# Odd layer of a two-block transformer: attention in four groups of heads, interleaved with the projections and with part of the output projection

### Which function is being tuned?

```python
def _odd_mixer(h, hc, w_in, w_out, q_g, k_g, rel_bias, ctx_out):
    W = NA_HEADS * HEAD_DIM

    def split(t):
        Bt, Lt = t.shape[0], t.shape[1]
        q = _rms(t[..., :W].reshape(Bt, Lt, NA_HEADS, HEAD_DIM), q_g)
        k = _rms(t[..., W:2 * W].reshape(Bt, Lt, NA_HEADS, HEAD_DIM), k_g)
        v = t[..., 2 * W:].reshape(Bt, Lt, NA_HEADS, HEAD_DIM)
        return q, k, v

    q, k, v = split(h @ w_in)
    qc, kc, vc = split(hc @ w_in)
    o = _neighbourhood_attention(q, k, v, kc, vc, rel_bias) @ w_out
...
# in second_block, for the odd (last) layer
        h = _rms(x, norm1_g[i]) * (1.0 + sc1) + sh1
        hc = _rms(y, norm1_g[i]) * (1.0 + csc1) + csh1
...
        x = x + g1 * o
        h = _rms(x, norm2_g[i]) * (1.0 + sc2) + sh2
        x = x + g2 * _swiglu(h, ffn_w_gate[i], ffn_w_up[i], ffn_w_down[i])
```

### Which lines change?

The panels are taken in another order: q, k and v of a group of four heads, then those of the next group. K and V of a group are in buffers of which there are two. While the projections of group g run, the pairs of group g-1 run as a background generator, one stage (scores, weights, each half of the transposes, output) in about three dense steps. The pairs of the last group run behind the first six of eight input chunks of the output projection, for all eight output chunks; the last two input chunks are a panel and a pass of their own, with the residual and the squares, so that there are 16 residual additions in place of 8. The context rows' norm is put behind the first k tiles, one row in three steps, instead of in one piece behind the first q tiles. The head norm has a scale 8 steps and a turn 14 steps behind its tile, and more buffers. Both fences go. The outputs of the first six chunks of heads are first copied to the place of q, and split once all projections are done.

```diff
-    for q in range(12):
-        add((("oqkv", q), 1), 2048, lambda i, q=q: kcols(i["od_w_in_2"][0], np.arange(q * 256, q * 256 + 256)))
+    for g in range(4):
+        for q in (g, 4 + g, 8 + g):
+            add((("oqkv", q), 1), 2048, lambda i, q=q: kcols(i["od_w_in_2"][0], np.arange(q * 256, q * 256 + 256)))
     for q in range(4):
-        add((("oo", q), 1), 2048, lambda i, q=q: kcols(i["od_w_out_2"][0], np.arange(q * 256, q * 256 + 256)))
+        add((("oo", 0, q), 1), 6 * 256, lambda i, q=q: kcols(i["od_w_out_2"][0][:6 * P], np.arange(q * 256, q * 256 + 256)))
+    add((("oo", 1, 0), 1), 2048, lambda i: kcols(i["od_w_out_2"][0][6 * P:], np.arange(D)))
     ffn(1)
...
+                    if grid:
+                        rc = []
+
+                        def ctx_row(k):
+                            if k == 0:
+                                rc.append(spread(1, d1))
+                            rows(1, k, k + 1, rc[0])
+                        rs_t[:] = [None, None]
+                        return hs, ctx_row
...
-                def __init__(self):
+                def __init__(self, ring, lags=None, u=U, uq=UQ):
+                    self.ring, self.lags, self.U, self.UQ = ring, lags, u, uq
                     self.n = 0
                     self.row = []
-                    self.u_free, self.q_free = [[], [], []], [[], []]
-
-                def push(self, b, t, tile, nh, g_row, rope, place_, query):
+                    self.u_free, self.q_free = [[] for _ in u], [[] for _ in uq]
+
+                def push(self, b, t, tile, nh, g_row, rope, place_, query, soon=False):
                     x = Rec(b=b, t=t, tile=tile, nh=nh, g=g_row, rope=rope, place=place_, n=self.n, query=query)
                     self.n += 1
                     self.squares(x)
+                    if self.lags:
+                        if soon:
+                            return x
+                        later(turns, self.lags[0], lambda: self.scale(x))
+                        later(turns, self.lags[1], lambda: self.turn(x))
+                        return
...
-            def tm_bank(p, i, h_ks, width=256):
-                b = FR.next()
-                b.free_too = []
+            def tm_bank(p, i, h_ks, ring, width=256):
+                b = ring.next()
+                b.free_too, free, b.free = [], b.free, None
                 for k in range(8):
                     t = dense(b.ap[:, 0:width], HH[:, k, i * P:i * P + P], HL[:, k, i * P:i * P + P],
                               p.h[:, k, 0:width], p.l[:, k, 0:width], k == 0, k == 7, k == 7, [h_ks[i >= 4][k]],
-                              *((p.w, b.free) if k == 0 else ()))
+                              *((p.w, free) if k == 0 else ()))
+                    step()
...
+                h_ks, ctx_row = norm(1, 1, True, True)
+                at_norm = now()
                 QT = buf("oqt", [P, 8, S], M0)
+                KT = [buf(f"okt{i}", [P, 2, 768], M0 + 26624 + 1536 * i) for i in range(2)]
+                VX = [buf(f"ovx{i}", [P, 4, 256], M0 + 4096 + 1024 * i) for i in range(2)]
+                VC = [buf(f"ovc{i}", [P, 2, 256], M0 + 6144 + 512 * i) for i in range(2)]
+                OH = buf("oh", [P, 8, S], M0 + 14336, F32R)
                 OL = buf("ol", [P, 8, S], M0 + 18432, F32R)
+                E = buf("oe", [P, 13, 256], M0 + 29696)
+                PB = [buf(f"opb{i}", [P, 1024], M0 + 12288 + 1024 * i) for i in range(2)] + [LT[0][:, :]]
+                PTB = [[buf(f"opt{i}{g}", [P, 512], M0 + w) for g, w in enumerate(ws)] for i, ws in enumerate(((7168, 7680), (33024, 34848)))]
+                ring, SB, OB, TR = Ring([banks[1], banks[2], banks[0]]), banks[4:6], banks[7], Ring([banks[6], banks[3]])
                 s_e = [sem(f"s_e{i}") for i in range(4)]
+                e_free, zero_t = [at_norm] * 4, [None]
 
                 def load_bias(h):
                     e_ = E[:, 3 * (h % 4):3 * (h % 4) + 3, :].rearrange("p v n -> p (v n)")
                     add("load", dst=e_, src=relb[h], sem=s_e[h % 4], free=e_free[h % 4])
 
+                pb_free, pt_free = [[], [], []], [[], []]
+                q_t, k_t, v_t, group_out = [None] * 4, [None] * 4, [None] * 4, [None] * 4
+                groups, o_ks, plain = [0], [None] * 8, [None] * 8
+
+                def pair(n):
+                    g4, c, i, j, jt = n // 8, n // 4, n % 4, n % 3, n % 2
+                    y, x = g4 % 2, c % 2
+                    halves = [slice(g * 64, g * 64 + 64) for g in range(2)]
+                    kt = KT[y][:, x, :]
+                    near = [(0, kt[:, i * P:i * P + 256])] if i < 3 else [(0, kt[:, 384:512]), (P, kt[:, 0:P])]
+                    keys = near + [(256, kt[:, 512:768])]
+                    z = {}
+
+                    def s1():
+                        v = [3 * ((2 * c + g) % 4) + (0, 1, 1, 2)[i] for g in range(2)]
+                        z["r"] = stat(2)
+                        u = add("pair_scores", p=[PB[j][:, g * 512:g * 512 + 512] for g in range(2)], s=[b.ap for b in SB],
+                                groups=[[(b.ap[:, o_:o_ + k.shape[-1]], QT[pp, c, i * P:i * P + P], k[pp, :])
+                                         for o_, k in keys for b, pp in zip(SB, halves)]],
+                                plus=[E[:, a::12 - a, :] for a in v], least=[3e38] * 2, nb=stat(2), sum=z["r"], es=None, sink=None,
+                                came=[q_t[g4], k_t[g4]], plus_t=[zero_t[0]] + [(s_e[h % 4], 16 * (h // 4 + 1)) for h in (2 * c, 2 * c + 1)],
+                                free=SB[0].free + SB[1].free, p_free=pb_free[j])
+                        for b in SB:
+                            b.free = [DVE(u)]
+                        z["a"] = ACT_(u)
+                        if i == 3:
+                            for h in (2 * c + 4, 2 * c + 5):
+                                if h < 16:
+                                    e_free[h % 4] = [DVE(u)]
+                                    load_bias(h)
+
+                    def weigh():
+                        z["e"] = DVE(add("pair_weights", r=z["r"], es=None, zz=None, inv=stat(2),
+                                         p=[PB[j][:, g * 512:g * 512 + 512] for g in range(2)], came=z["a"]))
+                        z["t"] = []
+
+                    def turn(g):
+                        b = TR.next()
+                        t = turn_blocks(b, [PB[j][:, k * P:k * P + P] for k in range(4 * g, 4 * g + 4)], [z["e"]])
+                        b.free = [evac(PTB[jt][g], b.ap, [t], free=pt_free[jt])]
+                        z["t"] += b.free
+                        pb_free[j] = [t]
+
+                    def out_():
+                        o4 = OB.ap[:, i * P:i * P + P]
+                        u = add("pair_out", out=[o4[pp, :] for pp in halves], p=PTB[jt], n=4, came=z["t"] + [v_t[g4]],
+                                v=[[V_[:, k, h * 64:h * 64 + 64] for V_, k in ((VX[y], i), (VX[y], (i + 1) % 4), (VC[y], 0), (VC[y], 1))]
+                                   for h in (2 * x, 2 * x + 1)], free=OB.free if i == 0 else [])
+                        pt_free[jt] = [PE(u)]
+                        if i == 3:
+                            if c < 6:
+                                plain[c] = evac(QT[:, c, :], OB.ap, [PE(u)])
+                                OB.free = [plain[c]]
+                            else:
+                                o_ks[c] = split(OB.ap, OH[:, c, :], OL[:, c, :], [PE(u)])
+                                OB.free = [o_ks[c]]
+                            if x:
+                                group_out[g4] = PE(u)
+                    return weigh, s1, out_, lambda: turn(0), lambda: turn(1)
+
+                def heads_part():
+                    fly, n = [None] * 4, 0
+                    while n < 32 or any(fly):
+                        new = n < 32 and n // 8 < groups[0]
+                        fly = [pair(n) if new else None] + fly[:3]
+                        n += new
+                        if not any(fly):
+                            yield
+                        for stage, age in ((0, 1), (1, 0), (2, 3), (3, 2), (4, 2)):
+                            if fly[age]:
+                                fly[age][stage]()
+                                yield
+
+                hd = Heads(TR, (8, 14), U[:2] + [LT[1][:, a:a + 256] for a in (0, 512)], UQ + [LT[1][:, 256:512]])
+
+                def old(g):
+                    while g >= 2 and group_out[g - 2] is None:
+                        bg()
+                    return [group_out[g - 2]] if g >= 2 else []
+
+                def place_q(g, i):
+                    at_ = [(448, 0, 64), (0, 64, P)] if i == 0 else [(i * P - 64, 0, P)]
+
+                    def place_(b2, t2):
+                        src = b2.ap[:, 0:256].rearrange("p (a n) -> p a n", a=2)
+                        for n0, a0, a1 in at_:
+                            q_t[g] = evac(QT[:, 2 * g:2 * g + 2, n0:n0 + a1 - a0], src[:, :, a0:a1], [t2], scale=Q("odq"))
```

(108 more changed lines are left out.)

7 lines of the change are left out of this document (removed).

### Where does the old version spend its time?

One profiled execution on the slowest core, in us unless ns is written; L12 is line 12 of the kernel. 1 busy time (PEld: TensorE's weight loads), 2 busy tenths in 40 slices (PEclk: granted clock), 3 DMA queues, 4 the chain that ended last, 5 costly groups with the idle time before them and its releaser, 6 DMA issues.

```text
span 3822.7 us, 49297 instructions
## 1 busy us (share of the span) xinstructions
PE 3616.7 (95%) x19450; PEld 2891.8 (76%) x19450; DVE 2053.1 (54%) x3673; ACT 1433.0 (37%) x2219; POOL 162.5 (4%) x270
## 2 busy tenths in 40 slices
PE   8889999999999899999999989899999989899999
PEld 6666677787776666778777866788888889677887
DVE  4645657777756466577884545532222442654333
ACT  3445643443234456434332344321212242643222
POOL 0000000000000000000001100100000131000000
PEclk9999999999999899999999889999999999999999
DMA  4111234334431212334343100011121111212322
GB/s 171 62 72 50 78 120 142 124 112 164 167 111 51 72 66 73 122 139 144 132 166 130 65 23 6 32 58 65 62 74 48 59 66 56 70 53 72 105 94 83
DMA packets 65944, 339.97 MB, mean 89 GB/s; under 512 B 6832, under 2 KB 8368, under 8 KB 39984
## 3 DMA queue, kind: packets, MB, share of 16 engines
q1 hardware_dynamic: 65712, 336.82, 24.9%
HBM read 328.40 MB, written 8.39 MB: 88 GB/s over the span
## 4 chain that ended last, share of the span: by engine, by line
PE 73%; DVE 16%; ACT 7%; issue 2%; DMA 1%; POOL 0%; DVEq 0%; ACTq 0%; SPq 0%; POOLq 0%
PE ps L1799 22%; PE ps L1800 21%; PE ps L1801 21%; DVE wl L2063 4%; PE ps L1788 3%; PE ps L1935 3%; DVE junk L2108 2%; PE ps L1808 2%; ACT wh L1954 2%; DVE ha L2071 1%; DVE tt L2071 1%; DVE hl L2071 1%; DVE u L2063 1%; DVE mg L2063 1%; PE ps L1815 1%
## 5 line engine op out<-in xcount | busy, mean ns | idle before, releaser
L2063 DVE TENSOR_TENSOR wl<-raw,wh 128x2048 fp32r<-128x2048 f32 (+2 forms) x275 | 545.4, 1983 | 395.1 <-ACT wh L1954 377.5
L1954 ACT ACTIVATE wh<-raw 128x2048 fp32r<-128x2048 f32 (+2 forms) x275 | 457.2, 1662 | 779.3 <-PE ps L1801 775.7
L1799 PE MATMUL ps<-hh,wh 128*128 128x512 f32 (+1 forms) x1184 | 427.8, 361 | 10.6 <-DVE hl L2071 7.8
L1801 PE MATMUL ps<-hh,wl 128*128 128x512 f32 (+1 forms) x1184 | 422.0, 356 | 0.0
L1800 PE MATMUL ps<-hl,wh 128*128 128x512 f32 (+1 forms) x1184 | 421.8, 356 | 0.0
L1799 PE MATMUL ps<-xhb,wh 128*128 128x512 f32 x848 | 375.7, 443 | 11.9 <-DVE xlb L2063 11.9
L1800 PE MATMUL ps<-xlb,wh 128*128 128x512 f32 x848 | 342.2, 404 | 0.0
L1801 PE MATMUL ps<-xhb,wl 128*128 128x512 f32 x848 | 341.8, 403 | 0.0
L1799 PE MATMUL ps<-xha,wh 128*128 128x512 f32 x704 | 279.3, 397 | 5.4 <-DVE wl L2063 3.9
L1800 PE MATMUL ps<-xla,wh 128*128 128x512 f32 x704 | 278.1, 395 | 0.0
L1801 PE MATMUL ps<-xha,wl 128*128 128x512 f32 x704 | 278.0, 395 | 0.0
(11 more groups left out here) (299 smaller groups left out, 6946.3 us busy)
## 6 DMA issues: line engine op xcount, KB each, us to landing
raw<-in_wts SPq DMA_DIRECT2D x199, 1024.0 KB, 4.8
lt<-in_wts SPq DMA_DIRECT2D x110, 512.0 KB, 3.4
raw<-in_wts SPq DMA_DIRECT2D x44, 512.0 KB, 3.5
raw<-in_wts SPq DMA_DIRECT2D x28, 448.0 KB, 3.2
x_scratch<-xt SPq DMA_DIRECT2D x3, 2048.0 KB, 11.2
xt<-x_scratch SPq DMA_DIRECT2D x3, 2048.0 KB, 8.1
oe<-in_relb SPq DMA_DIRECT2D x16, 384.0 KB, 3.7
bt<-in_big SPq DMA_DIRECT2D x1, 2688.0 KB, 9.0
```

The costliest lines, as they stand in the source:

```text
L1799: T.matmul(u.out, u.sh, u.mh, start=u.first, stop=False)
L1801: i = T.matmul(u.out, u.sl, u.mh, start=False, stop=u.last)
L1954: A.activation(u.h, u.raw, ACT.Copy).then_inc(*act.inc())
L2063: V.tensor_tensor(o_, a, b, op).then_inc(*dve.inc())
```

### How long did it take before?

| | before |
|---|---|
| median of 3 runs | 3827.87 us (3827.61 to 3827.95) |
| profiled execution, its own time | 3824.58 us |
| profiled execution, span of the trace | 3822.7 us |
| mean granted TensorE clock | 0.974 |
| TensorE matmul busy | 3616.7 us, 95% |
| VectorE busy | 2053.1 us, 54% |
| ScalarE busy | 1433.0 us, 37% |
| GpSimd busy | 162.5 us, 4% |
| chain that ended last | TensorE 73%, VectorE 16%, ScalarE 7% |

### Faster or slower?

Change in run time: -0.21%.

Over ten runs each, the kernel before took 3824.33 us (3822.02 to 3827.95) and the changed one 3817.65 us (3814.48 to 3819.48). The ratio is 0.9979, with a 95% interval of 0.9970 to 0.9988: faster by 6.7 us or 0.2%, where 29 us were forecast. The time is 19 us above the forecast 3799 us.

What follows compares the result with a forecast made beforehand. TensorE was taken to bound the odd layer, its matmul work unchanged; 13 + 4 + 15 + 3 - 3 - 3 = 29 us less, from 3827.9 to about 3799 us. No range was given, only an opposite case near 3837 us.

Steps and rivals of the forecast that it cites:

- 22 us of TensorE's idle time: Odd layer: 13 us less in norm and projections, 15 in attention, minus 3 for the last pass and 3 for new waits.
- 7 us of clock: Odd layer, higher granted TensorE clock: 4 us around context norm and projections, 3 us in the attention.
- interleaving takes away the attention's idle time: Odd layer's attention run beside dense work: 15 of TensorE's 19.4 us idle time removed.
- the 13 us: Odd layer's norm and projections: spread context rows and later head-norm turns remove most of 16.3 us waits for VectorE.
- The 15 us: Odd layer's attention with its fences: 15 of 19.4 us TensorE idle time counted as removed by interleaving.
- the comparison that carried the step: Even layer already interleaves such a chain with dense work; its attention's waits cost 0.8 and 0.5 us in 120 us.
- The danger named in the forecast: Opposite case: some 150 inserted stages each cost TensorE 0.25 us refill, 38 us, ending near 3837 us; no chance given.
- 3 us given back by the short last pass: Output projection's end: with two input chunks in the last pass, sums end some 3 us behind the matmuls.
- New waits at group ends: Odd layer: short waits at group ends and during the last group, where stages follow faster, may take 3 us.

### Why was the prediction wrong?

**The direction was right; the size was not.** The forecast was 29 us less: 22 us of TensorE's idle time and 7 us of clock. With ten runs each the kernel went from 3824.33 to 3817.65 us, 6.7 us less, ratio 0.9979 (0.9970 to 0.9988). Of the 22 us that are missing, 15 are idle time that stayed, and 7 are clock that TensorE's busy time does not show.

**The step that failed: that interleaving takes away the attention's idle time.** The forecast took TensorE's 19.4 us idle in the attention, counted 15 us of them as removed, and 13 us more of the waits for the head norm and the context rows. Taken together, TensorE's idle time in norm, projections and attention was 39.4 us before and 29.5 us after, 9.9 us less and not 28. By place, the 13 us came in large part: up to the first scores 10.3 us are left, where norm and projections had 20.0 us. The 15 us did not come at all: from the first scores to the end of the attention, now beside the projections, 19.2 us are idle, where the attention alone had 19.4. And with the norm of the eight context rows put back in one piece, everything else as changed, the kernel took 3823.65 us, ratio 1.0001 (0.9991 to 1.0010), the same as before. In the odd layer's trace the spread rows are worth 4.8 of 6.6 us. All the rest of the change together, running the attention behind the projections included, brought 1.8 us.

**Main cause: TensorE now idles at the places where a group's attention starts beside the projections' own short chains.** In the changed kernel 15.3 us of idle time lie between the first scores and the projections' end, and 12.6 us of them in the three stretches of 40 us where a group starts; two stretches of 40 us in mid group have 0.2 and 0.7 us. Each engine takes its share of the kernel's one list in order. At the second start the second scores stood 2.5 us behind a VectorE that was at the 2.29 us low half of a weight panel, with the first scores' reduction next in its list. When the groups entered ten steps later, past that panel, with the stages at 4.3 in 12 dense steps for 3.9, all such waits fell from 7.8 to 2.3 us, but waits of transposes for one of their two banks, while ScalarE served the q tiles' head norm, rose from 0.7 to 6.6 us, and the kernel took 3819.02 us. With the late start kept and the head norm's square, sum and root left out beside the attention, which leaves part of the computation undone, the starts' idle time halved (4.1, 3.8 and 4.8 us to 2.1, 1.8 and 2.1 us), and the kernel took 3809.54 us; against the kernel before, each time run beside it, that is 14.7 us less and not 4.5. So about half of what the starts lose hangs on that chain, in the kernel with the late start; whether through the work that it puts on VectorE, ScalarE and GpSimd or through its place in their lists, no run tells. Filling and draining by themselves do not set the time: with the pipeline held and not drained between groups, and its stages somewhat closer together, the two starts lost 1.3 us each, but the time was 3820.52 us, since waits came elsewhere. What makes the remaining 2 us of each start was not isolated.

The Trainium skill, "PSUM — Partial Sum Buffer", section "Engine vs sequencer instructions", states of three of the engines that they work in order: "ScalarE/VectorE/GpSimdE queues are strict FIFO." The 2.5 us wait behind the panel's low half agrees with it.

**Why the comparison that carried the step was a bad one.** The even layer also interleaves its attention, and there the attention's own matmuls wait for only 0.8 and 0.5 us in the 120 us from 2200 to 2320 us; that was taken over. But TensorE's waits in the same 120 us of the kernel before are longer elsewhere:

```profile
PE ps L1808 <- DVE u L2063: 4.8, 6, 1.9
PE ps L1920 <- DVE hl L2063: 4.3, 2, 2.5
PE ps L1920 <- ACT af L1965: 2.3, 1, 2.3
...
```

TensorE is idle for 14.3 us of the 120, and the even attention's first scores come only at 2234.9 us. Beside the attention, from 2235 to 2320 us, it is idle for 8.1 us of 85, at a granted clock of 0.86, and 6.6 us of that are waits of the work that the attention runs beside. Counting the attention's own waits alone left those out; whether the attention causes them, no run shows. Besides, there the head norm ends before the attention begins, at a fence. In the odd layer ten q and k tiles of the next group pass through square (ScalarE), sum (VectorE), root (GpSimd), scale (VectorE), turn (TensorE) and copy (ScalarE), while the pairs pass through scores, reduction, exponential, weights, turn and copy on the same engines, with one set of score banks and two transpose banks for both. Busy shares did not warn: VectorE was 106 of 242 us busy there and ScalarE 124. When the attention's stages were put 1.36 times as close together (5.3 places in 12 dense steps for 3.9), and every round of its pipeline given five such places, idle time grew from 15.3 to 23.6 us and the kernel to 3828.57 us. And when, with the late start, the head norm's square was moved three steps back, one kind of wait (5.3 us) vanished, another grew from 6.6 to 11.2 us, a third from 0.9 to 7.3 us, and the kernel took 3827.65 us.

**The clock came back, and about as much was spent on changes of work.** The forecast counted 7 us for a higher granted clock. Stretch by stretch, length times what the clock lacks of full speed falls from 20.4 us (28.9 x 0.26 + 131 x 0.04 + 57 x 0.02 + 139 x 0.04 + 47.4 x 0.02) to 14.6 us (65.1 x 0.09 + 241.9 x 0.01 + 89.7 x 0.07), so some 6 us came at most. By TensorE's busy time in each stretch, in place of its length, it is 3.5 us (16.2 to 12.7 us), since part of the slow time was idle time. But the busy time did not fall, 360.0 and 360.4 us, so some 4 us of work were added. The trace shows a place for them. This is the changed kernel in mid group, without any wait:

```profile
3148.56 0.28 PE L1903 MATMUL ps<-wh,hl 128*128 128x256 f32 x1
3148.76 1.13 PE L2037 MATMUL ps<-okt,oqt 64*128 64x256 f32 x8
3149.83 0.39 PE L1901 MATMUL ps<-wh,hh 128*128 128x256 f32 x1
3150.05 0.28 PE L1902 MATMUL ps<-wl,hh 128*128 128x256 f32 x1
3150.17 0.28 PE L1903 MATMUL ps<-wh,hl 128*128 128x256 f32 x1
```

Dense matmuls start 0.12 us apart; the scores start 0.20 us after the last one, and the second dense one 0.22 us after the first. So a visit of scores or output costs 0.08 + 0.10 us, and one of transposes 0.08 us. The transposes are quicker in two portions of four (0.36 us each) than eight in a row (1.11 us), which gives part of it back: a pair with scores, output and both turns takes about 3.33 us out of the dense stream, against 3.19 us for such a pair at 3344.93 us in the kernel before (the pairs there without a wait take 3.13 to 3.40 us). That makes 0.14 x 32 = 4.5 us, an estimate. The danger named in the forecast, 0.25 us for each of 150 stages, 38 us in all, was the right mechanism, and its sum is about an eighth of that.

**The end of the layer was right in size.** The forecast counted 3 us given back by the short last pass, since the sums would end some 3 us behind the matmuls. The idle time at the end rose by 2.8 us, from 4.0 us in the whole output projection to 6.8 us from the last pass on. TensorE waited for GpSimd's last sum there, 3.4 us where 1.9 us had been lost at that place before, and for a bank that a residual still held, 1.3 us, which the forecast did not name (changed kernel, 3409 to 3446 us):

```profile
PE ps L1890 <- POOL sa L2414: 3.4, 1, 3.4
...
PE ps L1901 <- DVE xx L2173: 1.3, 1, 1.3
```

**A wait that the forecast did not have.** The first six chunks of heads are split only when all projections are done, and TensorE stands for 3.3 us ahead of the output projection, because ScalarE makes the high half of the next panel (1.47 us) before it starts on the first split, and TensorE needs the split's two halves. The wait begins at 3342.5 us, and 1.5 us of it fall in the time of the last group's attention (3344.3 to 3408 us). Another 2.3 of the 3.9 us idle there are the fourth group's start, where the second scores wait for VectorE again.

**New waits at group ends were counted with 3 us.** It was seen that group bounds would cost something, and 3 us were set against 15. In truth the first three starts alone took 12.6 us.

### What carries over to other kernels?

Idle time in a stage can be filled only if the stage beside it leaves the helper engines' lists free at the moments when they are needed, and a busy share of 50% does not say that. Before counting on overlap, write down for one period which short steps of both chains stand on the same in-order engine and which banks they share, at the start and end of each group as well as in its middle. Where another stage is taken as the model, count all of TensorE's idle time in it, the waits of the work beside it too. And undo the cheap parts of a change one by one: here the moved context rows carried 4.8 of the 6.6 us, and everything else together, the interleaving included, 1.8 us.

### What did the runs show of the hardware?

GpSimd's root of a tile of 128x4 took 1.01 us where VectorE was at small operations, and 2.93 us where it ran beside VectorE's 2.29 us subtraction for a panel (kernel with the late start):

```profile
3202.30 1.01 POOL L2417 TENSOR_TENSOR st<-st 128x4 f32<-128x4 f32 x1
...
3206.45 2.29 DVE L2168 TENSOR_TENSOR wl<-raw,wh 128x2048 fp32r<-128x2048 f32 x1
3206.68 2.93 POOL L2417 TENSOR_TENSOR st<-st 128x4 f32<-128x4 f32 x1
```

Of the 30 such roots beside the attention, the six that took over 1.3 us (2.39 to 2.93 us) all started 0.2 to 0.3 us after a subtraction for a panel had started.

The Trainium skill, "SBUF — State Buffer", section "SBUF: two separate sides", states that a VectorE operation with two SBUF inputs and a GpSimd operation that reads SBUF exclude each other from a shared pair of ports, and that the later of the two is blocked until the other ends. The pair of rows agrees: the root ends 0.87 us behind the subtraction. So a panel's low half holds up the head norm in two ways, in VectorE's list and on GpSimd.
